# Attention core in pairs of heads, with bias rows masked ahead and kept in DRAM

**Trace summary.** One profiled execution on the slowest core, in us unless ns is written; L12 is line 12 of the kernel. 1 busy time (PEld: TensorE's weight loads), 2 busy tenths in 40 slices (PEclk: granted clock), 3 DMA queues, 4 the chain that ended last, 5 costly groups with the idle time before them and its releaser, 6 DMA issues.

```text
span 1277.1 us, 20417 instructions; the slowest of 8 cores (1270.7 to 1277.1 us)
## 1 busy us (share of the span) xinstructions
PE 1244.6 (97%) x8593; PEld 1197.2 (94%) x8593; DVE 418.6 (33%) x777; ACT 410.5 (32%) x732; POOL 354.7 (28%) x168
## 2 busy tenths in 40 slices
PE   5999999999999999999999999999999999999997
PEld 4978999999999999999999999999999996799997
DVE  3282125252537362221222212226611015422223
ACT  4964353535325242211222211224412214420001
POOL 2536303121304243332333333333432104300000
PEclk9899999999999999999999999999999998989999
DMA  8413212121124222222222222222521248368882
GB/s 245 132 51 99 67 34 67 34 66 34 34 79 171 66 83 68 82 69 81 66 77 72 78 71 67 83 66 84 160 71 45 67 149 286 116 193 266 269 267 80
DMA packets 38042, 134.11 MB, mean 105 GB/s; under 512 B 4224, under 2 KB 6528, under 8 KB 37664
## 3 DMA queue, kind: packets, MB, share of 16 engines
q1 hardware_dynamic: 37952, 132.81, 33.6%
HBM read 129.97 MB, written 4.78 MB: 106 GB/s over the span
## 4 chain that ended last, share of the span: by engine, by line
PE 94%; DVE 3%; DMA 2%; ACT 1%; issue 1%; SPq 0%; ACTq 0%; DVEq 0%
PE ps L226 23%; PE ps L227 23%; PE ps L228 23%; PE ps L312 13%; PE ps L709 1%; PE ps L1342 1%; PE ps L1309 1%; PE ps L705 1%; PE ps L693 1%; DMA w_raw<-in_weights 1%; PE ps L1330 1%; DVE p_sq L276 1%; PE ps L257 1%; PE ps L718 1%; DMA res<-in_x_prefix 1%
## 5 line engine op out<-in xcount | busy, mean ns | idle before, releaser
L164 POOL TENSOR_TENSOR w_lo<-w_raw,w_hi 128x1024 fp32r<-128x1024 f32 x130 | 311.7, 2402 | 679.7 <-ACT w_hi L158 679.6
L226 PE MATMUL ps<-a_hi,w_hi 128*128 128x328 f32 x1104 | 349.2, 316 | 0.0
L227 PE MATMUL ps<-a_hi,w_lo 128*128 128x328 f32 x1104 | 346.3, 314 | 0.0
L228 PE MATMUL ps<-a_lo,w_hi 128*128 128x328 f32 x1104 | 344.8, 312 | 0.0
L226 PEld LDWEIGHTS ps<-a_hi,w_hi 128*128 128x128 f32 x1104 | 208.2, 189 | 3.8 <-issue 3.0
L227 PEld LDWEIGHTS ps<-a_hi,w_lo 128*128 128x128 f32 x1104 | 208.4, 189 | 0.8
L228 PEld LDWEIGHTS ps<-a_lo,w_hi 128*128 128x128 f32 x1104 | 208.5, 189 | 0.0
L158 ACT CAST w_hi<-w_raw 128x1024 fp32r<-128x1024 f32 x130 | 135.0, 1044 | 158.0 <-PE ps L228 148.8
L226 PE MATMUL ps<-b_hi,w_hi 128*128 128x328 f32 (+1 forms) x520 | 166.7, 321 | 10.1 <-DVE b_lo L505 10.0
L227 PE MATMUL ps<-b_hi,w_lo 128*128 128x328 f32 (+1 forms) x520 | 165.7, 319 | 0.0
L228 PE MATMUL ps<-b_lo,w_hi 128*128 128x328 f32 (+1 forms) x520 | 164.8, 317 | 0.0
(11 more groups left out here) (193 smaller groups left out, 1557.0 us busy)
## 6 DMA issues: line engine op xcount, KB each, us to landing
w_raw<-in_weights SPq DMA_DIRECT2D x158, 512.0 KB, 3.7
w_late<-in_weights SPq DMA_DIRECT2D x56, 512.0 KB, 5.5
k_raw<-in_bias_own SPq DMA_DIRECT2D x16, 320.0 KB, 3.9
res<-in_x_band SPq DMA_DIRECT2D x1, 2624.0 KB, 12.9
res<-in_x_band SPq DMA_DIRECT2D x4, 656.0 KB, 7.9
res<-in_x_prefix SPq DMA_DIRECT2D x4, 384.0 KB, 7.9
k_kc<-in_cache_kt SPq DMA_DIRECT2D x1, 1024.0 KB, 12.6
k_vc<-in_cache_v_rows SPq DMA_DIRECT2D x1, 1024.0 KB, 15.0
```

What stands on the lines that cost most here:

```text
L164: pool.tensor_tensor(self.lo[:, u % W_RING, :], self.raw[:, u % RAW_RING, :], f32(self.hi[:, u % W_RING, :]), ALU.subtract).then_inc(self. ...
L226: pe.matmul(out, w_hi, x_hi, start=first, stop=False)
L227: pe.matmul(out, w_lo, x_hi, start=False, stop=False)
L228: return pe.matmul(out, w_hi, x_lo, start=False, stop=last)
```

**Starting point.**

- median of 3 runs: 1281.01 us (1277.94 to 1347.75)
- the profiled execution's own time: 1278.95 us
- its span on the slowest core: 1277.1 us
- spans of the 8 cores: 1270.7 to 1277.1 us
- TensorE (PE) busy: 1244.6 us, 97%
- VectorE (DVE), ScalarE (ACT), GpSimd (POOL) busy: 418.6, 410.5, 354.7 us
- attention core: first scores to first matmul of tail 1: 1051.96 to 1120.49 us
- PE busy from 1060 to 1103 us, and the granted clock: 43.00 of 43.00 us, 0.97
- the same from 1055 to 1060 us: 4.07 of 5.00 us, 0.59
- GpSimd in tail 0: one remainder (L164): 2.402 us for each unit

**Computes.**

```python
def _attend(q, k, v, bias, valid):
    s = jnp.einsum('bqhd,bkhd->bhqk', q, k, preferred_element_type=jnp.float32)
    s = s * (ATT_DH ** -0.5) + bias[None]
    if valid is not None:
        s = jnp.where(valid, s, NEG_INF)
    p = jax.nn.softmax(s, axis=-1)
    return jnp.einsum('bhqk,bkhd->bqhd', p.astype(v.dtype), v)
...
        valid = (r >= BAND_PAST - start)[None, None, None, :]
        return _attend(qc, kc, vc, bias, valid)
```

**Patch.** The bias rows are masked by GpSimd during tail 0, one for every three weight units, and stored to a DRAM tensor; the core then loads finished rows into a ring of six and GpSimd does nothing there. The items are taken two at a time: the scores of two heads are issued alternating between rows 0 to 63 and 64 to 127 of the array, and the products with the values alternate between columns 0 to 63 and 64 to 127. Probabilities and their turned copies get rings of four instead of two. The banks of the scores (two for each head), the one turning buffer and the two output banks stay as they were, and so does the work of each operation on VectorE and ScalarE.

```diff
+class Biases:
...
+    def load(self, sp, n):
+        kind, h = BIASES[n]
+        if n >= 2:
+            sp.wait_ge(self.masked, n - 1)
+        sp.dma_start(self.raw[:, n % 2, :self.width(n)], self.source["bias_" + kind][h]
+                     ).then_inc(self.raw_in[n % 2], 16)
+
+    def mask_one(self, pool, n):
+        if n == 0:
+            pool.wait_ge(self.mask_in, 16)
+        pool.wait_ge(self.raw_in[n % 2], 16 * (n // 2 + 1))
+        if n >= 2:
+            pool.wait_ge(self.out, 16 * (n - 1))
+        raw, made = self.raw[:, n % 2, :self.width(n)], self.made[:, n % 2, :self.width(n)]
+        if BIASES[n][0] == "own":
+            pool.tensor_tensor(made, self.mask, raw, ALU.subtract).then_inc(self.masked, 1)
...
+    def store(self, sp, n):
+        sp.wait_ge(self.masked, n + 1)
+        if n:
+            sp.wait_ge(self.out, 16 * n)
+        sp.dma_start(self.kept[n][:, :self.width(n)], self.made[:, n % 2, :self.width(n)]).then_inc(self.out, 16)
...
         for u in range(STARTS[phase] + ahead, STARTS[phase + 1] + RAW_RING):
             c.w.fetch(sp, u)
+            n = (u - STARTS[phase] - BIAS_FROM) // 3
+            if layer == 0 and 0 <= n < len(BIASES):
+                if (u - STARTS[phase] - BIAS_FROM) % 3 == 0:
+                    c.biases.load(sp, n)
+                elif (u - STARTS[phase] - BIAS_FROM) % 3 == 2:
+                    c.biases.store(sp, n)
...
             c.w.lower(pool, u)
+            n = (u - STARTS[phase] - BIAS_FROM) // 3
+            if layer == 0 and 0 <= n < len(BIASES) and (u - STARTS[phase] - BIAS_FROM) % 3 == 1:
+                c.biases.mask_one(pool, n)
...
         def fetch_bias(n):
...
+            if n >= BIAS_RING:
+                sp.wait_ge(s["topped"], n - BIAS_RING + 1)
+            w = width(ITEMS[n])
+            sp.dma_start(bias[:, n % BIAS_RING, :w], c.biases.kept[n][:, :w]).then_inc(bias_in[n % BIAS_RING], 16)
...
+        def scores(step):
+            if step:
+                pe.wait_ge(s["topped"], 2 * step)
+            if step < PAIRS:
+                for first, cols in ((0, slice(0, PAST)), (PAST, slice(OWN_AT, T))):
+                    for n in (2 * step, 2 * step + 1):
+                        r = slice(n % 2 * DH, (n % 2 + 1) * DH)
+                        w = cols.stop - cols.start
+                        m = pe.matmul(score_bank(n)[:, first:first + w], qt[r, step, DEC_S:], kt[r, step, cols])
+                        if first:
+                            m.then_inc(s["scored"], 1)
+                return
...
+        def mix(step):
+            if step < PAIRS:
+                pe.wait_ge(s["pt_made"], 2 * step + 2)
+                if step >= 2:
+                    pe.wait_ge(s["kept"], kept_of(("own", step - 2)))
                 for i in range(KT):
...
+                    for n in (2 * step, 2 * step + 1):
+                        r = slice(n % 2 * DH, (n % 2 + 1) * DH)
+                        m = pe.matmul(ps[r, 6 + step % 2, :P], v[:, i, n * DH:(n + 1) * DH], pt[:, n % RING, i, :],
+                                      start=i == 0, stop=i == KT - 1, tile_position=(0, r.start))
                 m.then_inc(s["mixed"], 1)
                 return
...
+        scores(0)
+        for step in range(TURNS):
+            if step + 1 < TURNS:
+                scores(step + 1)
+            turn(2 * step)
+            if step:
+                mix(step - 1)
+            turn(2 * step + 1)
+        mix(TURNS - 1)
...
+        for step in range(TURNS):
+            exponential(2 * step)
+            exponential(2 * step + 1)
+            keep_turned(2 * step)
+            if step:
+                keep_outs([("own", step - 1)])
+            keep_turned(2 * step + 1)
+        keep_outs([("stream", p) for p in range(PAIRS)])
...
+        for step in range(TURNS):
+            add_bias(2 * step)
+            add_bias(2 * step + 1)
+            normalise(2 * step)
+            normalise(2 * step + 1)
```

More of the change, by code:

```diff
@@ L79 @@
 TAIL0_UNITS = [("out", 0, d) for d in range(DK)] + ffn_units(0)
+BIASES = [("own", h) for h in range(HEADS)] + [("stream", g) for g in range(2)]
+BIAS_FROM = 12
 ATT_UNITS = [("att_k", p) for p in range(PAIRS)] + [("att_v", c, j) for c in range(4) for j in range(2)] + \
@@ L927, in gla, with __init__, place, width @@
     return stage
+class Biases:
+    def __init__(self, nc, a, sem):
+        self.source = a
+        self.kept = nc.dram_tensor("masked_bias", (len(BIASES), P, KEYS), F32).ap()
+        self.mask_in = sem("bias_mask_in")
+        self.raw_in = [sem(f"bias_raw_in{i}") for i in range(2)]
+        self.masked, self.out = sem("bias_masked"), sem("bias_out")
+    def place(self, place):
+        self.mask = place("bias_mask", [P, KEYS])
+        self.raw, self.made = place("bias_raw", [P, 2, KEYS]), place("bias_made", [P, 2, KEYS])
+    def width(self, n):
+        return KEYS if BIASES[n][0] == "own" else KEYS_S
+    def load(self, sp, n):
[13 more added lines that the diff above has]
+            pool.tensor_tensor(made, self.mask, raw, ALU.subtract).then_inc(self.masked, 1)
+        else:
+            pool.tensor_scalar(made, raw, -1.0, None, ALU.mult).then_inc(self.masked, 1)
+    def store(self, sp, n):
[3 more added lines that the diff above has]
+        sp.dma_start(self.kept[n][:, :self.width(n)], self.made[:, n % 2, :self.width(n)]).then_inc(self.out, 16)
 def tail(nc, c, a, layer, parts):
@@ L973, in tail @@
     y = place(f"{tag}_y", [P, DK, LN]) if plain else None
+    if layer == 0:
+        c.biases.place(place)
     x_in = [sem(f"{tag}_x_in{i}") for i in range(DK // 2)]
@@ L998, in _ @@
         ahead = LATE_RING if plain else RAW_RING
+        if layer == 0:
+            sp.dma_start(c.biases.mask, a["mask"]).then_inc(c.biases.mask_in, 16)
         for u in range(STARTS[phase] + ahead, STARTS[phase + 1] + RAW_RING):
             c.w.fetch(sp, u)
+            n = (u - STARTS[phase] - BIAS_FROM) // 3
[4 more added lines that the diff above has]
+                    c.biases.store(sp, n)
         if plain:
@@ L1203, in attention @@
     GROUPS = 2
+    RING, BIAS_RING = 4, 6
     KT = KEYS // P
@@ L1210, in attention @@
     qt = place("k_qt", [P, PAIRS, LN])
-    probs, pt = place("k_probs", [P, 2, KEYS]), place("k_pt", [P, 2, KT, P])
+    probs, pt = place("k_probs", [P, RING, KEYS]), place("k_pt", [P, RING, KT, P])
     top, total, rec = (place(f"k_{n}", [P, HEADS + GROUPS]) for n in ("top", "total", "rec"))
@@ L1218, in attention @@
     kc, vc = place("k_kc", [P, PAIRS, CACHE]), place("k_vc", [P, CACHE // P, D])
-    mask, raw, bias = place("k_mask", [P, KEYS]), place("k_raw", [P, 2, KEYS]), place("k_bias", [P, 2, KEYS])
+    bias = place("k_bias", [P, BIAS_RING, KEYS])
     qz = place("k_qz", [P, PAIRS, 2 * DEC_S])
-    names = ("q_done", "cache_in", "raw_in0", "raw_in1", "mask_in", "biased", "scored", "topped",
+    names = ("q_done", "cache_in", "scored", "topped",
              "exped", "inverse", "scaled", "turned", "pt_made", "mixed", "kept", "qz", "rms", "q_made")
@@ L1224, in attention @@
     c.att_kept, c.ATT_KEPT = s["kept"], PAIRS + 2 * PAIRS
-    raw_in = [s["raw_in0"], s["raw_in1"]]
+    bias_in = [sem(f"k_bias_in{i}") for i in range(BIAS_RING)]
     ps = c.banks.ps
@@ L1236, in width, with mixed_of, kept_of @@
         return KEYS if x[0] == "own" else KEYS_S
+    TURNS = len(ITEMS) // 2
+    def mixed_of(x):
+        return x[1] + 1 + (PAIRS if x[0] == "stream" else 0)
+    def kept_of(x):
+        return x[1] + 1 if x[0] == "own" else PAIRS + 2 * (x[1] + 1)
     OUTS = [("own", p) for p in range(PAIRS)] + [("stream", p) for p in range(PAIRS)]
@@ L1261, in _ @@
             c.w.fetch(sp, u)
-        sp.dma_start(mask, a["mask"]).then_inc(s["mask_in"], 16)
-        for n in range(2):
+        sp.wait_ge(c.biases.out, 16 * len(ITEMS))
+        for n in range(BIAS_RING):
             fetch_bias(n)
@@ L1266, in _ @@
         sp.dma_start(vc, a["cache_v_rows"].rearrange("(i p) d -> p i d", p=P)).then_inc(s["cache_in"], 16)
[L1267 to L1270, removed]
+        for n in range(BIAS_RING, BIAS_RING + LATE_RING):
+            if n < len(ITEMS):
+                fetch_bias(n)
+            c.w.fetch(sp, STARTS[4] + n - BIAS_RING)
         for key in order:
@@ L1299, in _ @@
             pe.wait_ge(c.banks.emptied[n % BANKS], n // BANKS + 1)
[L1301 to L1313, removed]
+        def scores(step):
[10 more added lines that the diff above has]
+                return
+            pe.wait_ge(s["qz"], 3)
+            pe.wait_ge(s["cache_in"], 32)
+            for n in (2 * step, 2 * step + 1):
+                out = score_bank(n)
                 for j in range(4):
-                    p = 4 * h + j
-                    r = slice(j * 2 * DEC_S, (j + 1) * 2 * DEC_S)
+                    p, r = 4 * (n - HEADS) + j, slice(j * 2 * DEC_S, (j + 1) * 2 * DEC_S)
                     pe.matmul(out[r, :CACHE], qz[:, p, :], kc[:, p, :], tile_position=(0, r.start))
```

(53 more changed lines are left out.)

**After the run.** Faster: a run takes 0.89% less time than it did.

The changed kernel took 1267.58 us in the median of 4 runs (1267.14 to 1268.69); the kernel before took 1279.47 us beside it. The ratio is 0.9911, with a 95% interval of 0.9894 to 0.9928, so the change made the kernel about 11 us faster. In the last two experiments (the heads split by a whole-array matmul, and the move alone) most executions, those of the kernel before beside them too, ran at a lower granted clock on several cores, so there only steps at a granted clock of 1.00, and whole cores with a mean clock of 0.98 or more, are read.

What follows compares the result with a forecast made beforehand. TensorE bounds the core at 6.42 us a pair; with overlap it needs 4.0, but a ScalarE loop sets 5.2. Gaining 1.2 us for each of 8 pairs, about 10, takes 1279 to 1270 us, range 1260 to 1283.

Steps and rivals of the forecast that it cites:

- The overlap, and its size: Attention core: matmuls on different halves overlap; a pair's scores fall 2.56 to about 1.3 us, products 2.48 to about 1.3.
- The loop through ScalarE: Pairs: exponential to turning 1.75 us, turning 0.69, previous products 1.3, turning 0.69, copy 0.67; 5.2 us with hand-overs, above TensorE's 4.0.
- The sum of the core: Attention core: 1.2 us gained for each of 8 pairs, about 10 us; tail 1 starts that much earlier.
- The cause of the overlap: Scores and products: overlap inferred from gla products issued to alternating row halves, 0.63 us against 1.05 on one half.
- The move: Masking and bias loads, off TensorE's path: moving them into the first FFN stage removes nothing there; that stage has room.
- The end of the core: Attention core's end: the last products, like the stream groups, stay as long as they are.
- The rival: Pairs: idle TensorE's clock falls to half, loop about 7.9 us, kernel near 1290 us; no chance of its own given.

**Why the prediction was right, and where it was too narrow.**

The main cause of the measured gain is that the matmuls of two heads on different halves of the array run at the same time. Before, TensorE was the bound and two heads took 6.42 us; with the change a pair takes 5.09 us. With the two heads issued one after the other and one small whole-array matmul put between them, and all else of the change kept, the pair took 7.06 us, 6.41 without the added matmuls: all of the gain in the pair was gone. A second, smaller part of the gain is a stretch at half clock that the kernel before had near the start of the core, and the changed kernel has not.

- **The overlap, and its size.** The prediction took it from other stages: two products of 64 rows in 0.63 us and stream scores on column groups that were busy 1.3 us together. It expected 1.3 us each for a pair's scores and products; they took 1.35 and 1.24. TensorE works 3.98 us for a pair (4.0 forecast).
- **The loop through ScalarE.** It said that TensorE's 4 us would not be reached, since exponential, scaling, turning, the previous products, turning and copy follow one another, 5.2 us; the trace has 5.09 and that very sequence on the chain. The loop is why TensorE's busy time fell by 23 us and the span by 11.4.
- **The sum of the core, in part by luck.** The attention core, from its first scores to tail 1, became 10.6 us shorter (57.92 instead of 68.53 us), where about 10 were forecast, eight times the gain of a pair; the kernel took 1267.58 us for 1270. But about 3.2 us of this came from a stretch at half clock that the prediction did not count, as shown below.
- **The cause of the overlap, too narrow.** The prediction tied it to issuing the halves in alternation. With the scores issued one head after the other they still took 1.36 us, and the kernel 1266.46 us; with the products issued so, these took 1.95 instead of 1.24 us, and the kernel 1271.31. What counts is that the two heads are neighbours in TensorE's queue; alternation saves 0.71 us for each pair, in the products alone.
- **The move, undervalued.** The prediction said that moving the masking removes nothing from the path. Alone that held: with only the move, a head took 3.20 us, as before. With the pairs it did not: masked in the core again, with rings of three rows, the kernel took 1272.49 instead of 1267.58 us, as a bias row came late at the start, the scaling took up to 1.88 us beside GpSimd, and TensorE's clock fell to half in between. The forecast of the loop had used a scaling of 0.56 us without saying that it needs GpSimd quiet; beside GpSimd its mean had been 0.825.
- **The end of the core.** The prediction said that the last products stay as long as they are. Those of the last pair took 2.29 us where the other pairs' took 1.24, with the granted clock at 0.67 in the stretch from 1094 to 1099 us, after TensorE had waited 1.89 us for a scaling; about 1 us was given back there.
- **The rival did not come in the changed kernel.** It had TensorE's clock fall to half in the pairs, with a loop of about 7.9 us, for 1290 us. TensorE was busy 26.43 of 35.00 us there and the granted clock was 1.00. With the masking in the core it came for two pairs of the profiled core: one of 7.24 us (granted clock 0.50 until 1062 us), and one of 7.49 us (0.66 from 1071 to 1075 us), in which TensorE had first waited 1.95 us for a scaling, in place of 1.11. A wait of 2.42 us in the pair behind it was not followed by a fall.

The stretch at half clock is in the kernel before, from 1055 to 1060 us, where the granted clock was 0.59. Its chain of waits there:

```profile
1055.93 1.33 PE ps L1330 x5
1057.26 2.00 PE ps L1309 x2
...
1059.69 1.28 PE ps L1330 x5
1060.97 2.10 PE ps L1342 x10
```

Two turnings (L1330), the scores of a head (L1309, and 0.43 us more at L1310) and its products (L1342) took 7.14 us, where the same steps later took 3.90 (0.69, 1.28, 0.69 and 1.24). In the changed kernel the clock at this place was 1.00, on all eight cores. Without the 3.2 us, and without the 1 us given back at the end, the core would have gained about 8.4 us, an estimate from these rows; that the measured 10.6 us are so near to eight times the gain of a pair is luck. Why the clock no longer fell there is open. It did fall there (granted clock 0.50) with the move alone, with the overlap broken by a whole-array matmul, and, on the profiled core, with the masking in the core again.

Of the collision of scaling and masking the Trainium skill says, in "SBUF — State Buffer", section "Who interferes with whom", that VectorE's operations in a mode that uses two ports, which a tensor_scalar such as the scaling can be in, and GpSimd exclude one another for a whole instruction. The trace agrees: a scaling that takes 0.55 us alone, begun 0.02 us after a mask of 1.54 us, took 1.87 us and ended 0.35 us after the mask.

**What to carry to other kernels.**

Where a stage is bound by TensorE and its matmuls use half of the rows or of the columns, put the work of two items on the two halves side by side in the queue; keep whole-array operations (here the turnings) from coming between them. Before counting the gain, follow the loop through the other engines: here half of TensorE's saving ended as idle time. An operation that was hidden behind a busy TensorE, like the masking on GpSimd, can come onto the path as soon as TensorE is faster, so price it again in the new order. Compare the granted clock of the same stretch in both kernels, too, before a gain is put down to the change's own mechanism.

**What the runs showed of the hardware.**

TensorE starts matmuls on a free half beside earlier ones that are still queued on the busy half. With the four score instructions of one head ahead of the four of the other, the eight took 1.36 us, no longer than alternating. With ten product instructions of one head ahead of ten of the other they took 1.95 us, 0.71 more than alternating. In both, the second head's first instruction started when three of the first head's had not yet started: 0.01 us after the first of four scores, and 0.71 us after the first of ten products, which start every 0.109 us. That fits a reach of about four instructions, the running one counted, an estimate from these two runs alone.

The Trainium skill, in "TensorE: Matmul & The Clock Gate", section "The mechanism", has matmuls on different tiles run at once, as 1.24 us for two heads shows; it also has them start and end strictly in program order. The measured 1.36 us for eight scores issued head after head do not agree with that: in strict order the second head could have begun only with the last of the first, and it began 0.01 us after the first of the first. The measurement decides.

A matmul of only 16 columns on the whole array between the two heads was enough to end the overlap (two heads in 6.41 us again), and took 0.33 us with its hand-overs.

TensorE kept its full clock (granted clock 1.00 from 1059 to 1094 us) through pairs in which it waited 1.11 us of every 5.09.
